# Two transformer blocks on one core: the gates' bias added by TensorE, modulation sums from rounded pairs, retention scores two heads at a time

**Profiler page.** One profiled execution on the slowest core, in us unless ns is written; L12 is line 12 of the kernel. 1 busy time (PEld: TensorE's weight loads), 2 busy tenths in 40 slices (PEclk: granted clock), 3 DMA queues, 4 the chain that ended last, 5 costly groups with the idle time before them and its releaser, 6 DMA issues.

```text
span 905.9 us, 12878 instructions
## 1 busy us (share of the span) xinstructions
PE 891.5 (98%) x4423; PEld 733.7 (81%) x4423; DVE 680.6 (75%) x961; ACT 548.2 (61%) x885; POOL 209.8 (23%) x218
## 2 busy tenths in 40 slices
PE   8999999999999999999999999999999999999996
PEld 6888877888887888888867889778788888888885
DVE  5867688765767578778686544699899897968984
ACT  6656776788557443443485446754775585656763
POOL 4696037545312011111005500014300000000001
PEclk9999999999999999999999999999999999999998
DMA  8656756666865899999646657634374098969941
GB/s 283 189 172 205 223 160 197 222 190 229 275 190 181 308 296 314 320 304 312 209 126 202 188 155 241 208 102 155 117 250 152 6 344 302 321 238 337 377 166 47
DMA packets 124007, 199.59 MB, mean 220 GB/s; under 512 B 9601, under 2 KB 73793, under 8 KB 123697
## 3 DMA queue, kind: packets, MB, share of 16 engines
q1 hardware_dynamic: 118048, 177.17, 59.6%
q0 software_dynamic: 5904, 21.71, 7.4%
HBM read 197.79 MB, written 2.62 MB: 221 GB/s over the span
## 4 chain that ended last, share of the span: by engine, by line
PE 86%; DVE 8%; issue 2%; DMA 1%; ACT 1%; POOL 1%; SPq 0%; ACTq 0%; DVEq 0%; POOLq 0%
PE lin L2926 21%; PE lin L2928 20%; PE lin L2927 20%; PE turn L3145 3%; PE sco L2928 2%; PE sco L2927 2%; PE sco L2926 2%; DVE w_lo L1913 2%; PE lin L3038 1%; PE lin L3039 1%; PE lin L3029 1%; DMA raw<-in_w_in_dram 1%; PE turn L3193 1%; PE sco L3266 1%; PE lin L3707 1%
## 5 line engine op out<-in xcount | busy, mean ns | idle before, releaser
L1913 DVE TENSOR_TENSOR w_lo<-raw,w_hi 128x1024 fp32r<-128x1024 f32 x220 | 288.3, 1323 | 104.6 <-ACT w_hi L1163 102.0
L1163 ACT ACTIVATE w_hi<-raw 128x1024 fp32r<-128x1024 f32 x220 | 229.1, 1059 | 104.5 <-PE lin L2928 84.0
L2926 PE MATMUL lin<-w_hi,a_hi 128*128 128x512 f32 (+2 forms) x600 | 237.2, 395 | 0.7 <-DVE w_lo L1913 0.5
L2928 PE MATMUL lin<-w_hi,a_lo 128*128 128x512 f32 (+2 forms) x600 | 230.6, 384 | 0.0
L2927 PE MATMUL lin<-w_lo,a_hi 128*128 128x512 f32 (+2 forms) x584 | 224.0, 384 | 0.0
L2926 PEld LDWEIGHTS lin<-w_hi,a_hi 128*128 128x128 f32 x600 | 112.8, 188 | 27.4 <-issue 4.5
L2928 PEld LDWEIGHTS lin<-w_hi,a_lo 128*128 128x128 f32 x600 | 112.8, 188 | 23.1
L2927 PEld LDWEIGHTS lin<-w_lo,a_hi 128*128 128x128 f32 x584 | 110.0, 188 | 19.9
L1127 POOL TENSOR_TENSOR arena<-x,rows 128x256 f32<-128x256 f32 x3 | 2.2, 744 | 195.3 <-DVE x L2904 195.3
L1069 POOL DMA_DIRECT2D arena<-in_w_ada_dram x32 | 17.0, 530 | 122.0 <-DVE mod L2016 121.5
L1041 POOL TENSOR_TENSOR mod<-mod,rows 128x1024 f32<-128x1024 f32 x16 | 38.1, 2382 | 24.9 <-ACT rows L1456 24.5
(11 more groups left out here) (572 smaller groups left out, 1886.3 us busy)
## 6 DMA issues: line engine op xcount, KB each, us to landing
raw<-in_w_in_dram SPq DMA_DIRECT2D x76, 512.0 KB, 4.1
arena<-in_w_ada_dram POOLq DMA_DIRECT2D x32, 512.0 KB, 5.6
raw<-in_w_ffn_gate_dram SPq DMA_DIRECT2D x22, 512.0 KB, 5.2
raw<-in_w_ffn_up_dram SPq DMA_DIRECT2D x22, 512.0 KB, 5.8
raw<-in_w_ffn_down_dram SPq DMA_DIRECT2D x22, 512.0 KB, 4.3
rows<-in_w_ada_dram SPq DMA_DIRECT2D x16, 512.0 KB, 4.2
raw<-in_w_o_dram SPq DMA_DIRECT2D x16, 512.0 KB, 4.7
raw<-in_w_gate_dram SPq DMA_DIRECT2D x16, 512.0 KB, 4.6
```

The source lines that it names most:

```text
L1163: act.activation(w_hi[:, s, :], raw[:, s, :], ACT.Copy).then_inc(hi_ready, 1)
L1913: dve.tensor_tensor(w_lo[:, s, :], raw[:, s, :], w_hi[:, s, :].bitcast(F32), ALU.subtract)\
L2926: pe.matmul(dst, l_hi, r_hi, start=start, stop=False)
L2928: return pe.matmul(dst, l_lo, r_hi, start=False, stop=stop)
```

**Starting point.**

| | us |
|---|---|
| median of 3 runs | 908.58 (907.78 to 908.63) |
| the profiled execution | 907.57 |
| its span in the profile | 905.9 |
| PE busy | 891.5 (98%) |
| DVE busy | 680.6 (75%) |
| ACT busy | 548.2 (61%) |
| POOL busy | 209.8 (23%) |

**Computes.**

```python
mod = jax.nn.silu(c) @ w_ada[l] + b_ada[l]
sh1, sc1, g1, sh2, sc2, g2 = jnp.split(mod, 6, axis=-1)
u = modulate(rmsnorm(h, norm_mix_g[l]), sh1, sc1)
z = u @ w_in[l]
rq, rk, rv, rg, dq, dkv, iq, ik, iw = _split_cols(z, IN_SPLITS_2)
...
scores = jnp.einsum('bnihd,bnjhd->bhnij', qc, kc) * intra_decay[None, :, None]   # retention, 8 heads of 64
...
ga, gb = jnp.split(jax.nn.sigmoid(u @ w_gate[l] + b_gate[l]), 2, axis=-1)
h = h + g1[:, None, :] * ((ga * y_ret + gb * y_dsa) @ w_o[l])
u2 = modulate(rmsnorm(h, norm_ffn_g[l]), sh2, sc2)
h = h + g2[:, None, :] * hier_moe(u2, ...)
```

**Modification.** It has five parts.

1. *Gates' bias.* ACT rounds the whole bias (128x2048) to `bias_hi`; DVE makes `minus_r`, a column that is -1 in its first two rows, and `bias_parts`, whose first row is minus the bias and whose second is the high part less the bias. Two matmuls with these ahead of each gate block put the bias into both token tiles' banks, and the block's products accumulate on it. ACT then takes the tanh straight from PSUM, one unit after the block's last, and DVE no longer evacuates gates.
2. *Modulation sums.* ACT rounds, DVE subtracts the last four of six groups of 1024 columns in the last but one slice of the FFN (e = 9). Each sum is then two rounded matmuls (`column_sums`). All of them stand before `jn0`; those between the indexer's steps go.
3. *Retention's scores.* Those of heads 2 and 3, 4 and 5, 6 and 7 are issued together behind the weighing of heads 1, 3 and 5.
4. *Start.* The gain's row is fetched ahead of x and turned ahead of it; two dummy matmuls fewer behind x.
5. SP's first expert load waits for ACT's evacuation of `gt3` in place of DVE's.

The diff, cut to its core:

```diff
     order += [(f"jn{n}", DK, "act") for n in (0, 1, 2, 3, 4, 5, 6, 8, 7)]
-    order += [(f"gt{n}", DK, "dve") for n in range(4)]
+    order += [(f"gt{n}", DK, "act") for n in range(4)]
     order += [("ro0", DK, "dve"), ("ro1", DK, "dve"), ("do0", DK // 2, "dve"), ("do1", DK // 2, "dve")]
...
         fold = sb("fold", [40, 20])
+        ones_r = sb("ones_r", [P, 1], F32R)
+        minus_r = sb("minus_r", [P, 1], F32R)
...
         rows_r = rounded("rows", [P, 4, D])
-        mod_r = rounded("mod", [P, 4, D])
+        bias_raw = rows[:, 2:4, :].rearrange("p a n -> p (a n)")
+        bias_parts = rows_r[:, 2:4, :].rearrange("p a n -> p (a n)")
+        mod_r = rounded("mod", [P, 6, D])
         arena_r = rounded("arena", [P, N_ARENA])
...
         gate2, bt3 = carve(bt2, NT, 2 * D)
+        bias_hi = arena_r[:, bt2:bt2 + 2 * D]
         idq_t = mod[:, 0:2 * D].rearrange("p (g n) -> p g n", g=8)
...
             sp.dma_start(cst[:, 0:P], consts[:, 0:P]).then_inc(ident_in, 16)
-            sp.dma_start(x[:, 0, :], ins["x"][0, 0:P, :]).then_inc(x_in[0], 16)
             sp.dma_start(rows[0:DK, 0, 0:P], ins["ln_mix_pre"].rearrange("a (k p) -> (a k) p", p=P))\
               .then_inc(rows_in[0], 16)
+            sp.dma_start(x[:, 0, :], ins["x"][0, 0:P, :]).then_inc(x_in[0], 16)
             load("in0")
...
                     for name in BLOCK_NAMES:
-                        if BLOCKS[name][1] + BLOCKS[name][2] == unit_at[0]:
-                            if BLOCKS[name][3] == "act":
-                                evacuate(name)
-                        if name in ("gt0", "gt1", "gt2") and sum(BLOCKS[name][1:3]) + 2 == unit_at[0]:
-                            gate_tanh(name)
+                        late = 1 if name[:2] == "gt" else 0
+                        if BLOCKS[name][1] + BLOCKS[name][2] + late == unit_at[0] and BLOCKS[name][3] == "act":
+                            evacuate(name)
...
-                    if kind == "in" and n >= 8:
+                    if kind == "gt":
+                        i = act.activation(gate2[:, t, n * W:(n + 1) * W], lin[:, bank + t, :], ACT.Tanh, scale=0.5)
+                    elif kind == "in" and n >= 8:
...
                         act.activation(st("route", 30, 1), ones[:, :], ACT.Sqrt)
-                    one(e, u, e == n - 1)
+                    one(e, u, e == n - 1, behind_first=modulation_high if e == n - 2 else None)
                     u += 2 if e == n - 1 else 6
...
                 unit_at[0] = u
+            def modulation_high():
+                act.activation(ones_r[:, :], ones[:, :], ACT.Copy)
+                for g in range(2, 6):
+                    act.wait_ge(ada_done, (g + 1) * DK)
+                    act.activation(mod_hi[:, g - 2, :], mod[:, g * D:(g + 1) * D], ACT.Copy).then_inc(mod_rounded, 1)
...
+            act.wait_ge(early_summed, 2)
+            act.activation(mod[:, 6 * W:8 * W], lin[:, 0:2, :].rearrange("p a n -> p (a n)"), ACT.Copy)\
+               .then_inc(early_out, 1)
...
-            act.wait_ge(early_summed, 2)
+            act.wait_ge(early_summed, 3)
...
-            act.wait_ge(early_summed, 3)
-            for n in range(2):
-                act.activation(mod[:, (6 + n) * W:(7 + n) * W], lin[:, n, :], ACT.Copy).then_inc(early_out, 1)
+            act.wait_ge(early_summed, 5)
+            odd = mod[:, 8 * W:12 * W].rearrange("p (a b n) -> p a b n", a=2, b=2)[:, :, 1, :]
+            act.activation(odd, lin[:, 0:2, :], ACT.Copy).then_inc(early_out, 1)
...
+            act.wait_ge(early_summed, 6)
+            act.activation(mod[:, 10 * W:11 * W], sco[:, 0, :], ACT.Copy).then_inc(early_out, 1)
...
             turned_copy("rt3", [(rt_t[:, 3, :], bank_of("rt3"), 1.0)])
+            act.wait_ge(rows_in[2], 48)
+            act.activation(bias_hi, bias_raw, ACT.Copy).then_inc(bias_high, 1)
             fill(0, "jn7")
...
                 done = evac["dve"]
-                if kind == "gt":
-                    dve.wait_ge(rows_in[2], 48)
-                    bias = rows[:, 2 + n // 2, (n % 2) * W:(n % 2) * W + W]
-                    for t in range(NT):
-                        i = dve.tensor_tensor(gate2[:, t, c], lin[:, bank + t, :], bias, ALU.add)
-                    i.then_inc(done, 1)
-                elif kind in ("pa", "ro"):
+                if kind in ("pa", "ro"):
                     gate = gate1 if kind == "pa" else gate2
                     if kind == "ro":
-                        dve.wait_ge(tanh_ready, NT + 4)
+                        dve.wait_ge(evac["act"], BLOCKS["gt3"][4])
                     for t in range(NT):
...
-                def one(e, u, last=False, shift=0, shift_e=0, beside=None):
+                def one(e, u, last=False, shift=0, shift_e=0, beside=None, ahead=None):
                     dve.wait_ge(turn_hi, pairs0 + e + 1 + shift_e)
...
                     for j in range(1 if last else 6):
+                        if ahead is not None and j in (1, 3):
+                            ahead(j - 1)
                         if j == 3:
...
                                               op0=ALU.add, op1=ALU.mult))
+            def modulation_low(g0):
+                for g in (g0 + 2, g0 + 3):
+                    dve.wait_ge(mod_rounded, g - 1)
+                    dve.tensor_tensor(mod_r[:, g, :], mod[:, g * D:(g + 1) * D], mod_hi[:, g - 2, :].bitcast(F32),
+                                      ALU.subtract).then_inc(mod_split, 1)
...
+            dve.wait_ge(bias_high, 1)
+            dve.scalar_tensor_tensor(out=minus_r[:, :], in0=ident[:, 0:1], scalar=-1.0, in1=ident[:, 1:2],
+                                     op0=ALU.mult, op1=ALU.subtract)
+            dve.scalar_tensor_tensor(out=bias_parts, in0=bias_hi.bitcast(F32), scalar=ident[:, 1:2], in1=bias_raw, op0=ALU.mult, op1=ALU.subtract).then_inc(bias_split, 1)
             fill(1)
...
                     start, stop = kt == 0, kt == nk_all - 1
+                    if start and name[:2] == "gt":
+                        pe.wait_ge(bias_split, 1)
+                        n, start = int(name[2:]), False
+                        for t in tokens:
+                            pe.matmul(lin[:, 2 * (number % 2) + t, :], minus_r[:, :].broadcast_to([P, P]),
+                                      bias_parts[:, n * W:(n + 1) * W], start=True, stop=False)
                     for t in tokens:
...
-            def ada_sums(n0, n1):
-                pe.wait_ge(ada_done, DK * ((n1 + 1) // 2))
-                for n in range(n0, n1):
-                    pe.matmul(turn_bank(f"ad{n}"), ones[:, :].broadcast_to([P, P]), mod[:, n * W:(n + 1) * W],
-                              start=True, stop=True).then_inc(turned, 1)
+            def column_sums(bank, n):
+                g, c = n // 2, slice(n % 2 * W, (n % 2 + 1) * W)
+                pe.wait_ge(mod_split, g - 1)
+                every = ones_r[:, :].broadcast_to([P, P])
+                pe.matmul(bank, every, mod_hi[:, g - 2, c], start=True, stop=False)
+                return pe.matmul(bank, every, mod_r[:, g, c], start=False, stop=True)
...
+            pe.wait_ge(rows_in[0], 16)
+            pe.transpose(sco[:, 0, 0:DK], rows[0:DK, 0, 0:P], ident[0:DK, 0:DK]).then_inc(gain_turned, 1)
...
-            pe.wait_ge(rows_in[0], 16)
-            pe.transpose(sco[:, 0, 0:DK], rows[0:DK, 0, 0:P], ident[0:DK, 0:DK]).then_inc(gain_turned, 1)
...
-            keep_clock(8)
+            keep_clock(6)
...
                     else:
-                        pe.wait_ge(ada_done, 4 * DK)
-                        early_sum(0, 6)
+                        for b in range(2):
+                            column_sums(lin[:, b, :], 6 + b).then_inc(early_summed, 1)
                         last_down(e, u)
...
-            ada_sums(4, 6)
+            for n in (4, 5):
+                column_sums(turn_bank(f"ad{n}"), n).then_inc(turned, 1)
             pe.wait_ge(x_ready, NT + 1)
-            pe.wait_ge(ada_done, 5 * DK)
-            early_sum(2, 8)
+            column_sums(lin[:, 2, :], 8).then_inc(early_summed, 1)
+            pe.wait_ge(early_out, 1)
+            for b, n in enumerate((9, 11)):
+                column_sums(lin[:, b, :], n).then_inc(early_summed, 1)
             turn_u(0)
             turn_u(1)
-            early_sum(1, 7)
-            pe.wait_ge(early_out, 1)
+            column_sums(sco[:, 0, :], 10).then_inc(early_summed, 1)
+            pe.wait_ge(early_out, 2)
             block_loop("jn0", 3, "u")
...
                 fill(IDX_FILL[g])
-                if g < 3:
-                    ada_sums(9 + g, 10 + g)
-            for i in range(HEADS + 1):
-                if i == 0:
-                    fill(RET_FILL[0])
-                if i < HEADS:
-                    pe.wait_ge(freed["act"], TURNS[f"rt{i // 2}"][2])
-                    if i < 2:
-                        pe.wait_ge(relud, HEADS)
-                    else:
-                        pe.wait_ge(decayed, i - 1)
```

(53 more changed lines are left out.)

10 lines of the change are left out of this document (2 added, 8 removed).

**Effect.** The kernel needs nearly the same time, 0.34% more.

The changed kernel takes 911.46 us (median of 7 runs, 910.24 to 911.68), the kernel before 908.44 (7 runs, 907.51 to 908.63). The ratio is 1.0034, with a 95% interval of 1.0022 to 1.0046: slower by 3 us, clear of noise. The profiled execution took 911.68 us, with a span of 910.0. PE is busy for 889.0 us, 2.5 less than in the earlier trace rows, and yet finishes later.

The account below looks back on a forecast made before the run. PE bounds the kernel, together with DVE in two late stages. Profiled 907.57 + 1.0 (retention's end) + 2.0 (slow clock) - 0.8 (after it) + 0.1 (start) = 909.9, or 910.9 us against the median; range 904.0 to 913.0.

Parts of the forecast that it names:

- case A: The forecast itself: PE waits ahead of the gates and the slow clock follows; 910.9 us, bounds 909.3 to 912.3, chance 0.52.
- The wait: Ahead of the first gate block PE waits for DVE's bias parts, ready at 574.6: 4.6 us, hidden by nothing.
- The clock: Behind the wait TensorE's clock falls to its slow level; 4.0 us at half pace lose 2.0 us.
- case B: The wait without the slow clock, if the wait is below 2.7 us: 908.9 us, chance 0.25.
- The end of retention: DVE's last decay step and PE's turns behind it come 1.0 us later, or 3.0 with the slow clock.
- by DVE 0.85: In retention, counting DVE's late start and saved evacuations, its last decay step would be 0.85 us late.
- DVE waits a few tenths: In retention DVE waits a few tenths of a us for paired scores where PE is the later one.
- the 2.5 to 3.5 that was to show case A: Sign at retention's end: DVE's last decay step 2.5 to 3.5 us later than before shows case A.
- Behind 640: After retention the fourth gate's evacuation leaves DVE: -0.8 us, bounds -1.3 and -0.3.
- The sums' new place: At 465 to 470 five pairs (2.3 us) replace three sums (2.85): put at 0, bounds -0.5 and +0.3.
- The start: At the kernel's start the gain's row goes ahead of x: +0.1 us, bounds -0.4 and +0.4.
- Case C: The wait ahead of the gates stays away or is short: 904.0 us, faster, chance 0.15.

Follow-up runs that it names:

- experiment 5: The run of bias_at_jn6: the changed kernel with the bias prepared earlier, beside units of 512 columns; 904.27 us.
- clock_kept_short: The changed kernel with 19 dummy matmuls filling PE's wait ahead of the first gate block; 908.84 us.
- single_scores: The changed kernel with retention's scores one head at a time as before; 912.16 us.
- bias_alone: The kernel before with only the gates' bias moved to PE, prepared early as in bias_at_jn6; 908.51 us.
- bias_by_dve: The changed kernel with the gates' bias added by DVE as in the kernel before; sums, paired scores and start stay changed; 907.88 us.
- bias_at_jn6: The changed kernel with the bias fetched and prepared earlier, ACT's rounding right behind the jn loop's last evacuation, DVE's parts one split later; 904.27 us.
- experiments 3, 6 and 8: bias_by_dve, 907.88 us; bias_at_jn6 with single-head scores, 905.62; bias_alone, 908.51, and bias_at_jn6 with fp32 sums at their old places, 906.74.
- bias_early: The changed kernel with the bias fetched and prepared earlier, ACT's rounding 17 us forward, beside units of 256 columns; 909.07 us.
- experiment 1: The run of bias_early: the changed kernel with the bias prepared earlier, beside units of 256 columns; 909.07 us.
- clock_kept: The changed kernel with 34 dummy matmuls in PE's wait ahead of the first gate block, which took 7.5 us; 911.69 us.

**Why the prediction was right.**

It forecast 910.9 us as case A, the wait and the slow clock, and 911.46 was measured. The net terms, in the order of the prediction:

- **The wait.** Forecast 4.6 us of idle PE by the chain of ACT's rounding, ACT's split, DVE's subtraction and DVE's parts; the trace shows 4.44, and a first gate row at 574.63 without the late start, where 574.6 was forecast, with the links 1.81, 1.11, 1.15 and 2.56 from start to start (rounding to split, split to subtraction, subtraction to minus ones, those to the bias matmuls). (The idle time is below the 4.7 by which the row is late, since it counts from the modelled end of the matmul before.) That nothing hides it is shown by experiment 5: 4.7 us at the end.
- **The clock.** Taken at 2.0 from the pace at the start and from the fall at the end; clock_kept_short against the changed kernel gives 2.2. The size was partly luck. The prediction had one trace, in which the clock fell 2.7 us after the last matmul of the run; in the twelve traces that are now there this takes 2.0 to 5.1 us, in three of them over 4.2. Behind the wait it took 2.3 us in the changed kernel and 4.1 in single_scores, and the loss was 2.3 and 1.5. The condition of case B, a wait below 2.7 us, was therefore no sharp one. Case B itself is what clock_kept_short ran: 908.84 against 908.9 forecast.
- **The end of retention** was mis-sized. Forecast +1.0 without the clock; in clock_kept_short the last decay step is 1.8 late beyond the start (626.98 + 0.30 - 625.47), and the first matmul behind the turns, 636.37 before and 638.12 there, 2.05. The step that failed is the choice of +1.0 after "by DVE 0.85" and "DVE waits a few tenths". The waits are 0.36 and 0.26 and add up, so the prediction's own terms gave 1.5. The rest of the miss is 0.3 at DVE ahead of the step and 0.25 in the chain behind it, and I can't name these. With the slow clock the last decay step is 4.0 late, beyond the 2.5 to 3.5 that was to show case A.
- **Behind 640** I forecast -0.8 for the fourth evacuation. From the matmul behind the turns to the one near the end the changed kernel goes from 4.28 to 3.46 late beyond the start: -0.8. Nearly all of it is won by 690, and up to there it is 0.8 in every kernel that has the gates off DVE, bias_alone too, and nothing (0.03) in bias_by_dve, which has the old evacuation and the old tanh. So it is the move of the gates; the evacuation and the tanh weren't tested apart.
- **The sums' new place** and the FFN at 0: between 454 and 548 the traces with the change keep their distance to before within 0.1 us. The wait of the earlier trace rows is 0.83 in place of 0.57, more than the 0.6 that the prediction allowed, and costs nothing: the turns behind it start within 0.03 us of those of the kernel before in every trace, starts taken off.
- **The start.** +0.1 forecast, 0.63 in the profiled trace, 0.11 in the mean of nine.

Of the 1.8 us between 909.9 and the 911.68 of the profiled execution, 1.05 are the end of retention, 0.2 the clock and 0.5 the start. The forecast of 910.9 missed the median by only 0.6, because it added the 1.0 by which the profiled execution of the kernel before was faster than its median, and the changed kernel's profiled execution was 0.2 slower than its own. That is luck, and it hides the mis-sized retention.

Case C was the same mechanism taken away: 904.0 forecast, and bias_at_jn6, in which the wait is gone, took 904.27. Here too the number is better than its terms: the end of retention was put at -3.9, and about the turns behind it bias_at_jn6 is 2.6 to 2.8 earlier; the 1.0 added for the median hides the rest. The statement that in retention PE and DVE bound together is what experiments 3, 6 and 8 show.

What would have made the change a gain stood in the trace of the kernel before: between 536 and 550 ACT and DVE idle for 1.5 to 1.8 us ahead of most units (0.65 and 0.81 ahead of one), while behind 568 the bias is on PE's path.

**What to carry to other kernels.**

When work moves to the bounding engine in order to relieve a second one, the preparation that it needs has to be placed by the engines that prepare: where they have slack and the consumer's units are long, not just ahead of the use. Two engines that bound a stage together have to be relieved together. Here relief of PE alone left a net delay of +0.1 us, relief of DVE at 1.8 us of PE's time one of +0.5, and both together gained 3.4. And a wait on TensorE like the one of 4.4 us here is to be priced with the slow clock behind it: 1.5 us in one trace and 2.3 in another. A last point is on method: a kernel compared with another across such a wait (single_scores) can differ by that much for a reason that has nothing to do with the edit, so the clock's rows are to be read in both.

**What the runs showed of the hardware.**

The clock also fell behind waits that were shorter than the 4.4 us of the change. In bias_early PE idled for 0.98 us (from 554.54), worked for 1.7, and idled for 1.87 (from 557.21). The clock fell at about 559.9, when PE was back at work:

```profile
557.00:558.00 1.00, 0.21 (x2) 0.01 (x1) 1.00 (x2) 0.80 (x5) 0.00 (x0) 1.00 0.86 289
558.00:559.00 1.00, 0.00 (x0) 0.00 (x0) 1.00 (x2) 0.84 (x5) 0.01 (x1) 1.00 0.44 168
559.00:560.00 1.00, 0.92 (x7) 0.95 (x8) 1.00 (x2) 0.89 (x1) 1.00 (x1) 0.95 0.01 4
560.00:561.00 1.00, 1.00 (x7) 1.00 (x6) 1.00 (x2) 0.18 (x1) 0.92 (x2) 0.50 0.94 180
```

It came back at about 563.3, after 3.4 us at half pace, some 1.7 us lost, not much less than the 2.2 behind the wait of 4.4. The fall came 2.7 us after PE had stopped for the second time. Whether the second wait would have done it alone isn't shown, and by the times in experiment 1 four of the eleven executions probably went without it. The Trainium skill, page "TensorE: Matmul & The Clock Gate", section "A second HAM failure mode: psum-queue depth-cycling", tells of a kernel in which short idle times between groups of matmuls, often enough, bring the clock down. This trace has only two such waits, so it agrees no further than that the clock fell behind them.

From PE's last matmul to the fall of the clock the traces have no fixed time. At the end of the run it is 2.7 us in the kernel before, 5.1 in the changed kernel and 2.0 in bias_alone. With the same wait of 4.44 us it was 2.3 us in the changed kernel and 4.1 in single_scores. In clock_kept_short and clock_kept, where dummy matmuls fill the wait, the clock stayed at 1.00.
